# A four-mixer trunk on one core: layer 0's rotation tables on VectorE alone, its level masks on GpSimd, and small mixer operands on array tiles

## What was changed

In layer 0 VectorE builds the rotation tables of all eight poles. A round now multiplies entries 1 to m by entry k, which is already in the table, so that no running power is squared; the last round has 127 entries and, with 512 columns of scratch, goes in two passes. GpSimd builds the level masks at the start, by clears and selections, instead of VectorE by shifts and comparisons. `tm` projects z into one bank and v with the dt columns into another, over the same slices of h, and `tm_dt` is gone; ScalarE copies four tiles instead of two. The S5 output matmuls have stationary operands of 32 columns, each group of four poles writing to four 32-partition strips, and real and imaginary parts go in separate sweeps; the S5 input matmuls go in such sweeps too.

```diff
...
@@ -211,7 +211,7 @@
         hT = v3(take(2048), KT)
         MIX_AT = at[0]
         mixT = v3(take(2048), 8)
-        zv = v3(take(1024), TT)
+        zv = v3(take(TT * TMW), TT)
         rk_raw = take(8 * 257)
         rk = v3(rk_raw, 8)
         pf = v3(take(2048), 8)
@@ -258,8 +258,7 @@
         p5 = p5raw.rearrange("p (b s c t) -> p b s c t", b=2, s=2, c=2)
         y5, g5, q5, g5s = (v3(p5raw[:, i * 512:(i + 1) * 512], 2) for i in range(4))
 
-        cpad_re = mixT[:, 0:4, :].rearrange("p m (a t) -> p (m a) t", a=2)
-        cpad_im = mixT[:, 4:8, :].rearrange("p m (a t) -> p (m a) t", a=2)
+        cpad_re, cpad_im = (v3(mixT[:, i, :], 8) for i in range(2))
 
         sil = v3(take(512, 2048), 2)
         av = v3(take(512), 2)
@@ -289,8 +288,6 @@
         ncm, ael = small_tile(4), small_tile(4)
         dtr, dta, dte, dtl, dtu, sa, gst, amx = (small_tile(8) for _ in range(8))
         dtr3 = v3(dtr, 2)
-        pw = sb("pw", [P, 3, 4])
-        pw_v = sb("pw_v", [P, 3, 4])
         S_AT = ("dt", "da", "r", "k", "r2", "mag", "sin", "cos")
 
         def S(name):
...
@@ -474,8 +467,8 @@
 
         ATT_TILES = (("S0e", 0, (0, 2)), ("S0o", 0, (1, 3)), ("S1e", 1, (0, 2)), ("S1o", 1, (1, 3)))
 
-        READER = {"lw": (rk_act, 1), "la": (rk_act, 2), "lg": (rk_act, 3), "kks": (rk_ss, 1), "zv0": (zv_out, 1),
-                  "zv1": (zv_out, 2), "dt": (dt_out, 1), "bon": (rk_bonus, 1), "xt": (ssd_xs, 1), "dA": (ssd_l, 1),
+        READER = {"lw": (rk_act, 1), "la": (rk_act, 2), "lg": (rk_act, 3), "kks": (rk_ss, 1), "z0": (zv_out, 1),
+                  "v0": (zv_out, 2), "z1": (zv_out, 3), "v1": (zv_out, 4), "bon": (rk_bonus, 1), "xt": (ssd_xs, 1), "dA": (ssd_l, 1),
                   "dB": (ssd_l, 2), "d1": (ssd_l, 3), "sc0": (ssd_sc, 1), "sc1": (ssd_sc, 2), "sy": (ssd_y, 1),
                   "vt": (rk_tok, 1), "bkt": (rk_tok, 2), "syt": (mix_done, mix_n("ssd")), "qs": (att_ss, 1),
                   "ks": (att_ss, 2), "P0": (att_pt, 1), "P1": (att_pt, 2), "P2": (att_pt, 3), "ya": (att_n, 1),
@@ -508,7 +501,7 @@
             [("h", q) for q in range(4)] + [("fm", 4), ("fm", 0), ("fm", 1), ("bu", 0), ("bu", 1), ("fm", 2)]
             + [("bu", 2), ("bu", 3), ("bu", 4), ("fm", 3), ("bu", 5), ("bu", 6), ("bu", 7), ("fm", 5)]
             + ["lw", "la", "lg", "kks", ("fm", 6), "bon", ("fm", 7), "vt", "bkt"] + [(n, 0) for n in PRODUCT_TILES]
-            + ["zv0", ("X", 0, 0), "y5", ("X", 0, 1)] + T_(0, 1) + [("X", 0, 2), "zv1"] + T_(0, 2) + ["glu", ("X", 0, 3), "dt"]
+            + ["z0", "v0", ("X", 0, 0), "y5", ("X", 0, 1)] + T_(0, 1) + [("X", 0, 2), "z1", "v1"] + T_(0, 2) + ["glu", ("X", 0, 3)]
             + T_(0, 3) + ["o5", ("X", 0, 4)] + T_(0, 4) + [("X", 0, 5), ("fm", 8)] + T_(0, 5)
             + [("X", 0, 6), "xt"] + T_(0, 6) + ["qs", "ks", ("Z", 0), "sc0", "sc1", ("U", 0), "dA", "dB", "d1", "S", ("Y", 0)]
             + [(n, 1) for n in PRODUCT_TILES] + ["S0e", "S0o", ("X", 1, 0), "S1e", "S1o", ("X", 1, 1)]
...
@@ -580,35 +573,30 @@
             q = u[1] // 4
             steps_done(sp, v, ("g", q, u[2]) if u[2] < GUQ - 1 else ("G", q, 2), (u[1] % 4,) if q < 2 else range(4))
 
-        def rotation_tables(do, eng, layer, j0, n, tmp_, pw):
-
+        def rotation_tables(do, eng, layer, tmp_):
 
             tt_op = eng.tensor_tensor
-            js = slice(j0, j0 + n)
-            do(eng.memset(e_re[:, js, 0:1], 1.0))
-            do(eng.memset(e_im[:, js, 0:1], 0.0))
-            do(eng.tensor_copy(pw[:, 0, 0:n], s5p[:, layer, 0, js]))
-            do(eng.tensor_copy(pw[:, 1, 0:n], s5p[:, layer, 1, js]))
+            do(eng.memset(e_re[:, :, 0:1], 1.0))
+            do(eng.memset(e_im[:, :, 0:1], 0.0))
+            do(eng.tensor_copy(e_re[:, :, 1:2], s5p[:, layer, 0, :].unsqueeze(2)))
+            do(eng.tensor_copy(e_im[:, :, 1:2], s5p[:, layer, 1, :].unsqueeze(2)))
             k = 1
             while k < T:
-                tmp = tmp_[:, 0:n * k].rearrange("p (j t) -> p j t", j=n)
-                c_ = bc(pw[:, 0, 0:n], [P, n, k], 2)
-                s_ = bc(pw[:, 1, 0:n], [P, n, k], 2)
-                re, im = e_re[:, js, 0:k], e_im[:, js, 0:k]
-                do(tt_op(e_re[:, js, k:2 * k], re, c_, ALU.mult))
-                do(tt_op(tmp, im, s_, ALU.mult))
-                do(tt_op(e_re[:, js, k:2 * k], e_re[:, js, k:2 * k], tmp, ALU.subtract))
-                do(tt_op(e_im[:, js, k:2 * k], re, s_, ALU.mult))
-                do(tt_op(tmp, im, c_, ALU.mult))
-                do(tt_op(e_im[:, js, k:2 * k], e_im[:, js, k:2 * k], tmp, ALU.add))
+                m = min(k, T - 1 - k)
+                n = min(8, tmp_.shape[1] // m)
+                for j in range(0, 8, n):
+                    js = slice(j, j + n)
+                    tmp = tmp_[:, 0:n * m].rearrange("p (j t) -> p j t", j=n)
+                    c_, s_ = (e[:, js, k:k + 1].to_broadcast([P, n, m]) for e in (e_re, e_im))
+                    re, im = e_re[:, js, 1:m + 1], e_im[:, js, 1:m + 1]
+                    to_re, to_im = e_re[:, js, k + 1:k + m + 1], e_im[:, js, k + 1:k + m + 1]
+                    do(tt_op(to_re, re, c_, ALU.mult))
+                    do(tt_op(tmp, im, s_, ALU.mult))
+                    do(tt_op(to_re, to_re, tmp, ALU.subtract))
+                    do(tt_op(to_im, re, s_, ALU.mult))
+                    do(tt_op(tmp, im, c_, ALU.mult))
+                    do(tt_op(to_im, to_im, tmp, ALU.add))
                 k *= 2
-                if k < T:
-
-                    do(tt_op(pw[:, 2, 0:n], pw[:, 1, 0:n], pw[:, 1, 0:n], ALU.mult))
-                    do(tt_op(pw[:, 1, 0:n], pw[:, 0, 0:n], pw[:, 1, 0:n], ALU.mult))
-                    do(tt_op(pw[:, 1, 0:n], pw[:, 1, 0:n], pw[:, 1, 0:n], ALU.add))
-                    do(tt_op(pw[:, 0, 0:n], pw[:, 0, 0:n], pw[:, 0, 0:n], ALU.mult))
-                    do(tt_op(pw[:, 0, 0:n], pw[:, 0, 0:n], pw[:, 2, 0:n], ALU.subtract))
 
         LAST_BANKS = (0, 1, 2, 7)
 
@@ -749,20 +737,14 @@
 
             def tm(layer, tt):
 
-                t = acquire(pe, layer, f"zv{tt}")
+                tz, tv = (acquire(pe, layer, f"{n}{tt}") for n in "zv")
                 for k in range(KT):
-                    w = unit(pe, layer, ("tm", k // 2))[:, (k % 2) * TMW:(k % 2) * TMW + 2 * GW]
-                    ins = mm(t, hT[:, k, tt * P:(tt + 1) * P], w, start=(k == 0), stop=(k == KT - 1))
-                filled(ins, f"zv{tt}")
-
-            def tm_dt(layer):
-                t = acquire(pe, layer, "dt")
-                for tt in range(TT):
-                    for k in range(KT):
-                        w = unit(pe, layer, ("tm", k // 2))[:, (k % 2) * TMW + 2 * GW:(k % 2 + 1) * TMW]
-                        ins = mm(t[:, tt * H:(tt + 1) * H], hT[:, k, tt * P:(tt + 1) * P], w,
-                                 start=(k == 0), stop=(k == KT - 1))
-                filled(ins, "dt")
+                    w = unit(pe, layer, ("tm", k // 2))[:, (k % 2) * TMW:(k % 2 + 1) * TMW]
+                    h = hT[:, k, tt * P:(tt + 1) * P]
+                    iz = mm(tz[:, 0:GW], h, w[:, 0:GW], start=(k == 0), stop=(k == KT - 1))
+                    iv = mm(tv[:, 0:GW + H], h, w[:, GW:TMW], start=(k == 0), stop=(k == KT - 1))
+                filled(iz, f"z{tt}")
+                filled(iv, f"v{tt}")
 
             def lora(layer):
                 need(pe, lora_in, layer, 1)
@@ -945,27 +927,31 @@
                 filled(ins, ("yt", c))
 
             def s5_input(layer, js):
-                for j in js:
-                    t = acquire(pe, layer, ("bu", j))
-                    if j == 0:
-                        need(pe, fm_out, layer, fm_n(4))
-                        pe.wait_ge(sw_sem, 16 * (layer + 1))
-                    rows = slice(32 * (j % 4), 32 * (j % 4) + 32)
-                    for i, w in enumerate((ww("b_re"), ww("b_im"))):
-                        ins = mm(t[:, i * T:(i + 1) * T], w[rows, (j // 4) * P:(j // 4 + 1) * P], u5[rows, j // 4, :],
+
+                ts = {j: acquire(pe, layer, ("bu", j)) for j in js}
+                if 0 in js:
+                    need(pe, fm_out, layer, fm_n(4))
+                    pe.wait_ge(sw_sem, 16 * (layer + 1))
+                for i, w in enumerate((ww("b_re"), ww("b_im"))):
+                    for j in js:
+                        rows = slice(32 * (j % 4), 32 * (j % 4) + 32)
+                        ins = mm(ts[j][:, i * T:(i + 1) * T], w[rows, (j // 4) * P:(j // 4 + 1) * P], u5[rows, j // 4, :],
                                  start=True, stop=True)
-                    filled(ins, ("bu", j))
+                        if i:
+                            filled(ins, ("bu", j))
 
             def s5_output(layer, t, js):
-                for j in js:
-                    if j == 0:
-                        need(pe, s5_c, layer, 1)
-                    need(pe, s5_h, layer, j + 1)
-                    o = t[:, (j // 4) * T:(j // 4 + 1) * T]
-                    mm(o, cpad_re[:, j, :], z5[:, j, 0, :], start=(j % 4 == 0), stop=False)
```

(92 more changed lines are left out.)

## The program it belongs to

```python
def s5_mixer(u, a_re, a_im, b_re, b_im, c_re, c_im, log_dt, d_skip, glu_w, glu_b, out_gain):
    ...
    mag = jnp.exp(dt * a_re)
    ab_re = mag * jnp.cos(dt * a_im)
    ab_im = mag * jnp.sin(dt * a_im)
    ...
    bu_re = jnp.einsum('gpc,bsgc->sbgp', bb_re, ug)
    bu_im = jnp.einsum('gpc,bsgc->sbgp', bb_im, ug)
    ...
    _, _, h_re, h_im = lax.associative_scan(s5_combine, (a_seq_re, a_seq_im, bu_re, bu_im), axis=0)
    y = (jnp.einsum('gcp,sbgp->bsgc', c_re, h_re)
         - jnp.einsum('gcp,sbgp->bsgc', c_im, h_im))
    y = y.reshape(bsz, seq, GROUP_WIDTH) + d_skip * uf
    h = jax.nn.gelu(y)
    out = h * jax.nn.sigmoid(h @ glu_w + glu_b)
    return rms_norm(out, out_gain)

def reference(...):
    for layer in range(DEPTH):
        h = rms_norm(x, ln_mix[layer])
        proj = h @ w_in[layer]
        xbc, z, dt_raw, qkv, rwkv_in, s5_in = jnp.split(proj, MIX_SPLITS, axis=-1)
        y_a = ssd_mixer(xbc, z, dt_raw, ...)
        y_b = dilated_attention(qkv, ...)
        y_c = rwkv7_mixer(rwkv_in, ...)
        y_d = s5_mixer(s5_in, ...)
        mixed = jnp.concatenate([y_a, y_b, y_c, y_d], axis=-1)
        x = x + mixed @ w_out[layer]
        ...
```

## Baseline

| what | us |
|---|---|
| median of 3 runs | 1534.42 (1533.87 to 1537.05) |
| the profiled execution | 1539.24, span 1537.4 |
| PE busy | 1447.5 (94%) |
| DVE busy | 442.9 (29%) |
| POOL busy | 212.7 (14%) |
| ACT busy | 212.6 (14%) |
| rotation tables of poles 0 to 3 on VectorE, layer 0 | 18.91 to 43.33 |
| rotation tables of poles 4 to 7 on GpSimd, layer 0 | 18.96 to 58.09 |
| first projection matmul (L746), layer 0 and layer 1 | starts at 13.54 and 508.24 |
| first matmul of the dense feed-forward part | 264.48 |

### Its profile

The page is one execution under the profiler, slowest core; times in us unless marked ns, Lnnn a source line. Parts: engine busy times, 40 slices in busy tenths (PEclk is TensorE's granted clock), DMA queues, the critical chain, the costliest instruction groups (busy, mean ns, idle before and its releaser), DMA issues.

```text
span 1537.4 us, 28102 instructions
## 1 busy us (share of the span) xinstructions
PE 1447.5 (94%) x12138; PEld 786.4 (51%) x12138; DVE 442.9 (29%) x886; ACT 212.6 (14%) x478; POOL 212.7 (14%) x418
## 2 busy tenths in 40 slices
PE   7779879999999898989899999999999999999997
PEld 6657765444444775866535345353453534535343
DVE  7997783000000378583310100101001010010100
ACT  2122221000001131221010101001010010100101
POOL 5743238500000225120000000000000000000000
PEclk9897999999999899999899999999999999999998
DMA  7211002444444330202299899998999989999894
GB/s 287 85 56 55 29 28 82 162 150 151 150 150 137 110 119 20 83 14 69 99 345 379 335 380 359 349 385 334 391 345 350 386 333 384 357 349 385 330 391 177
DMA packets 95441, 349.14 MB, mean 227 GB/s; under 512 B 10832, under 2 KB 10832, under 8 KB 95312
## 3 DMA queue, kind: packets, MB, share of 16 engines
q1 hardware_dynamic: 95312, 347.29, 60.8%
HBM read 346.20 MB, written 1.05 MB: 226 GB/s over the span
## 4 chain that ended last, share of the span: by engine, by line
PE 79%; DVE 17%; issue 1%; ACT 1%; POOL 1%; DMA 0%; ACTq 0%; DVEq 0%; SPq 0%; POOLq 0%
PE ps L1134 30%; PE ps L1172 15%; PE ps L1023 10%; PE ps L1050 5%; PE ps L746 3%; PE ps L1095 2%; PE ps L1105 2%; PE ps L993 2%; DVE arena L2001 1%; DVE arena L1983 1%; PE ps L1149 1%; DVE arena L1984 1%; PE ps L885 1%; DVE arena L1880 1%; PE ps L1003 1%
## 5 line engine op out<-in xcount | busy, mean ns | idle before, releaser
L1134 PE MATMUL ps<-ring,arena 128*32 128x512 f32 (+1 forms) x4608 | 464.2, 557 | 1.4 <-DVE arena L2199 0.7
L1134 PEld LDWEIGHTS ps<-ring,arena 128*32 128x32 f32 x4608 | 146.5, 110 | 305.1 <-issue 290.5
L1172 PE MATMUL ps<-ring,arena 128*32 128x256 f32 x4224 | 232.5, 379 | 0.0
L1172 PEld LDWEIGHTS ps<-ring,arena 128*32 128x32 f32 x4224 | 136.9, 110 | 91.5 <-issue 4.8
L1023 PE MATMUL ps<-ring,arena 128*128 128x512 f32 x352 | 156.6, 599 | 2.4 <-DVE arena L2040 1.4
L746 PE MATMUL ps<-arena,ring 128*128 128x256 f32 x576 | 132.2, 390 | 1.9 <-DVE arena L1757 1.9
L746 PEld LDWEIGHTS ps<-arena,ring 128*128 128x128 f32 x576 | 112.0, 196 | 22.4 <-issue 3.2
L2199 DVE TENSOR_TENSOR arena<-arena,ps 128x256 f32<-128x256 f32 (+1 forms) x72 | 27.8, 398 | 318.0 <-ACT arena L1512 318.0
L1023 PEld LDWEIGHTS ps<-ring,arena 128*128 128x128 f32 x352 | 66.7, 192 | 83.1 <-issue 81.8
L2193 DVE TENSOR_TENSOR x<-x,ps 128x512 f32<-128x512 f32 x36 | 24.7, 687 | 253.8 <-PE ps L1095 253.8
L1050 PE MATMUL ps<-ring,arena 128*128 128x512 f32 x176 | 77.4, 593 | 0.7 <-ACT arena L1489 0.7
(11 more groups left out here) (375 smaller groups left out, 1270.3 us busy)
## 6 DMA issues: line engine op xcount, KB each, us to landing
ring<-in_gu_moe SPq DMA_DIRECT2D x352, 512.0 KB, 6.1
ring<-in_d_moe SPq DMA_DIRECT2D x176, 512.0 KB, 7.1
ring<-in_mix_w SPq DMA_DIRECT2D x60, 516.0 KB, 4.2
ring<-in_gu_dense SPq DMA_DIRECT2D x44, 512.0 KB, 3.3
ring<-in_d_dense SPq DMA_DIRECT2D x22, 512.0 KB, 3.4
sw<-in_small_w SPq DMA_DIRECT2D x2, 928.0 KB, 10.3
x<-in_x SPq DMA_DIRECT2D x2, 512.0 KB, 4.9
out_x<-x SPq DMA_DIRECT2D x2, 512.0 KB, 3.9
```

Source lines behind the costliest of these rows:

```text
L1134: ins = mm(o, xgT[:, k, cols(g)], m, start=(k == 0), stop=(k == KT - 1))
L1172: ins = mm(ps[cols(j), 4 + g, 0:256], stationary(q, u, g), w[:, 256 * j:256 * j + 256], start=(u == 0), stop=(u == D_UNITS - 1))
```

## Forecast, written ahead of the run

Up to about 125 us VectorE's chain of waits in layer 0 was taken as the bound, with TensorE waiting. Savings of 11 + 3.5 + 3.0 = 17.5 us gave 1517 us, 8 times in 10 between 1511 and 1524.

## Timing with the edit

The edit saved 1.0% of the run time.

The changed kernel took 1521.17 us (median of 4 runs, 1517.82 to 1524.42), the kernel before 1535.74 us beside it; the ratio is 0.990, with a 95% interval of 0.9881 to 0.9918. That is 14.6 us less, where 17.5 us had been forecast. The profiled executions have spans of 1537.4 and 1522.3 us, 15.1 us apart.

What follows compares the result with a forecast made beforehand.

Steps and rivals of the forecast that it cites:

- first term: Layer 0 up to the decay scaling: work taken off VectorE's path (masks, tables, mixings, copies) saves 11 us.
- the others: Savings behind the decay scaling: 3.5 us in layer 0 and 3.0 us in layer 1, from dt matmuls and small changes.
- The tables: Layer 0, VectorE: tables for eight poles cost nearly the same as for four, 23.7 us, 0.7 less.
- The masks' 7.0 us: Layer 0, VectorE: the level masks leave its path, saving 7.0 us.
- The mixings: Layer 0, VectorE: with GpSimd idle, pairs take 1.7 instead of 2.55 us; two mixings save about 2.8 us.
- Two copies of 16 columns before the tables: Layer 0, VectorE: copies beside GpSimd's clearing, 0.5 us added to the saving.
- The bound by TensorE: Layer 0, first projection to decay scaling: 63.5 us against layer 1's 50.7, so up to 12.8 us can be had.
- Second term: The 4-column dt matmuls go, 5.79 and 3.81 us on the chain; 3.5 us counted in layer 0, 2.5 in layer 1.
- Small terms: S5 tiles of 32 columns save perhaps 0.8 us in layer 1; splitting z and v costs about 0.3 us there.
- The forecast 0.8 us in layer 1: The 32-wide S5 tiles save perhaps 0.8 us in layer 1, next to nothing in layer 0.
- The split into z and v: Projecting z and v separately costs about 0.3 us in layer 1.
- The way to a slower kernel: Masks slow the first normalisation, 64 weight loads cost 12 us, PSUM bank order adds waits: 1540 us; slower: 0.03.

## Looking back

### Why the prediction was right, and where its terms were off

**The outcome.** The forecast was 1517 us with a range of 1511 to 1524; the kernel took 1521.17 us, ratio 0.990 (0.9881 to 0.9918). The main cause is VectorE's path at the start of layer 0, up to the decay scaling, its last instruction before the first scan. With the new tables and masks alone, and the matmuls as before, the kernel took 1524.8 us, ratio 0.9932 (0.9907 to 0.9958), some 10.5 of the 14.6 us; with the dt columns alone it took 1534.07 us against 1535.32 us, ratio 0.9998 (0.9983 to 1.0013). Behind the decay scaling VectorE's path passes the time on unchanged: from it to the matmuls just ahead of the second projection of z and v, layer 0 took 50.4 us in all eight profiled executions, whichever parts of the change they had. That TensorE was busy 20 us less is no measure of the gain.

That the sum of 17.5 us came within 3 us of the measured 14.6 is in part luck. The first term, 11 us, was 2.35 us too small; the others, 6.5 us together, were too large: behind the decay scaling only 1.75 us more came in the profiled executions (15.1 less 13.35), a wait of 1.80 us that was not foreseen among it.

**First term, work off VectorE: right path, too small, and split wrongly.** 11 us were forecast up to the decay scaling, and the trace gave 13.35 us. Between the traces it falls apart like this:

| part of VectorE's path | before, us | after, us |
|---|---|---|
| up to the start of the tables | 18.91 | 17.24 |
| tables | 24.4 | 23.9 |
| level masks | 7.0 | 0 |
| two mixings | 7.80 | 3.54 |

The tables came out nearly as forecast, 0.5 us less instead of 0.7: eight poles in 23.9 us against four in 24.4. 35 squarings of 0.16 to 0.4 us went, and only the last round has twice as many instructions; the twice as wide instructions of the early rounds cost hardly more (0.17 us on 8 columns, 0.16 to 0.20 on 4). The masks' 7.0 us were counted as work, but put back on VectorE with GpSimd idle they cost 4.5 us. The mixings were expected to save 2.8 us and saved 4.3, because the later mixings that served as the measure themselves ran beside GpSimd. Two copies of 16 columns before the tables, 0.88 and 0.97 us beside GpSimd's clearing, fell to 0.17 and 0.20 us; 0.5 us had been counted for them. So 8.3 of the 13.35 us (2.5 + 4.3 + 1.5) were waiting for GpSimd. By an estimate from the traces the tables of before held about 1.2 us more of it: their instructions took 1.36 us in sum above the shortest of their size and shape, and those of the changed kernel 0.15 us. That leaves some 4 us of work.

Four long GpSimd instructions beside the mixings, and nothing else, brought 2.9 us of the 4.3 back; 24 of them beside the tables cost the whole kernel 18.5 us by the medians. The Trainium skill, page "SBUF — State Buffer", section "SBUF: two separate sides", states it as a lock on a shared pair of ports: of a GpSimd instruction and a VectorE instruction that is in a two-port mode, or has two SBUF inputs while GpSimd reads SBUF, the one that starts first holds the pair for its whole length and the other "fully blocks". The traces agree: a VectorE instruction of 0.17 us with both inputs in SBUF took 0.90 us beside GpSimd's of 1.13 us, though every second one slipped through at 0.18 us.

**The bound by TensorE: no limit that was met.** It was said that TensorE would allow at most 12.8 us, because layer 1, where VectorE waited for TensorE's products, took 50.7 us from the first projection to the decay scaling and layer 0 63.5 us. The changed layer 0 took 50.4 us (13.33 to 63.73), a little under that bound, and VectorE still sets it: its 4.5 us of masks, put back, moved the decay scaling by 4.24 us. What a further cut of VectorE's path would bring is not shown.

**Second term, the dt matmuls: mis-sized.** 3.5 us in layer 0 and 2.5 us in layer 1 were forecast, because 5.79 and 3.81 us of dt matmuls stood on the chain of waits. Taken away alone, they gave the kernel 1.3 us by the medians, with an interval of 2.6 us less to 2 us more. Take the stretch from the matmuls just ahead of the second projection of z and v to the next feature projection. In layer 0 it took 30.09 and 28.50 us in the two profiled executions with dt matmuls and 26.19 to 29.44 us, 27.7 in the mean, in the six without; in layer 1 26.72 and 25.45 us against 23.59 to 24.76, 24.2 in the mean. That is about 1.6 and 1.9 us. The chain had named the dt matmuls, but the next thing behind them was VectorE's gate: without them TensorE waits 1.6 to 3.2 us for it in layer 0, so the matmuls behind it start only 1.5 to 3.2 us earlier. What follows differs with the clock: from the gate's matmuls to the feature projection layer 0 took 7.0 and 7.1 us with the dt matmuls and 6.4 to 9.6 us without, the longest where the granted clock was 0.50 and eight matmuls of 128 columns took 2.05 instead of 1.13 us. In the changed kernel 2.8 us were gained in layer 1 up to the output projection, and 2.6 us of them were gone at the first expert matmul.

**Small terms.** The S5 input matmuls in their new order took as long as before (1.14 us for 12, against 1.15), and the output matmuls still wait for GpSimd. The forecast 0.8 us in layer 1 isn't seen: from the first projection to the matmuls ahead of the second projection of z and v it took 99.8 us in the kernel before and in the changed one, and 99.9 us with the tables and masks alone; other executions took 96.8 to 98.6 us, the one with the dt columns alone 96.9, so what the operands bring is lost in such differences. No run had them alone. The split into z and v cost next to nothing: 0.44 us for each pair of passes against 0.43 us for one of 512 columns. The way to a slower kernel, 1540 us, did not come about either. GpSimd's masks stretched one instruction of the first normalisation from 0.75 to 1.14 us, yet the first projection started at 13.33 us against 13.54.

**Missed: the same contention, turned round.** GpSimd's tables of layer 1 now reach their 512-column rounds earlier and fall beside VectorE's last group norm of layer 0, where an instruction of 0.43 us took 1.12. TensorE then waits 1.80 us for it. With these tables held back until the second normalisation the wait was gone, though the kernel's time, 1520.45 us, can't be told from 1521.17 us.

**Left open.** How the 4 us between the tables and masks alone (0.9932) and the whole change (0.990) divide between the dt columns and the S5 operands was not settled, since the intervals overlap. Nor is it shown why the clock is granted differently at the same place from one execution to the next.

### What to carry to other kernels

Before counting VectorE's busy time as work, look at what GpSimd does at that moment: the wait for it stands inside VectorE's durations, so compare the same instruction in a stretch where GpSimd is idle, not merely less busy. What hurt here is the length of GpSimd's instruction against VectorE's: short beside short (both about 0.2 us) was nearly free, and beside GpSimd's 1.13 us VectorE's instructions of 0.2 to 0.3 us took 0.9 to 1.1 us, each of them or every second one. Work on the chain of waits that fills TensorE's time while VectorE catches up is worth only what is ready behind it: the dt matmuls were 5.8 and 3.8 us on the chain and their stretches became about 1.6 and 1.9 us shorter. So look for the next releaser before taking a whole duration.

### What the runs showed of the hardware

- VectorE beside GpSimd: an instruction on 8 columns with both inputs in SBUF took 0.90 us instead of 0.17 beside GpSimd's 512-column additions of 1.13 us, a scaling on 1024 columns 1.14 instead of 0.75 us beside GpSimd's selections; the products that read one input from PSUM kept their 0.69 us beside GpSimd's additions of 0.73 us.
- In the kernel before, both engines ran 4- and 8-column instructions of the tables side by side, 0.16 to 0.20 us on VectorE and 0.20 to 0.25 us on GpSimd, with hardly any stretch.
- The granted clock after a pause differs between executions of the same code. The 32 router matmuls took 3.84 to 6.84 us over the eight profiled executions. Views by stretches of the kernel before and of the changed one (us; then busy time and count of PE, PEld, DVE, ACT and POOL; granted clock, DMA share, GB/s):

```profile
736.80:741.70 4.90, 4.70 (x32) 4.61 (x32) 1.52 (x5) 0.00 (x0) 0.00 (x0) 0.77 0.00 0
```

```profile
719.60:726.50 6.90, 6.83 (x33) 6.73 (x32) 1.19 (x3) 0.00 (x0) 0.00 (x0) 0.50 0.00 0
```

Both had the same two waits shortly before (1.64 and 1.01 us for VectorE's scaling); one was granted 0.77 in the mean and the other 0.50, which is the lower level, 1.2 GHz. A difference of 2 us between two traces in such a place is no verdict on a change.
